# Filling PE's gaps at stage borders in a decoder-layer kernel: k-outer prefix keys, value tiles in the retention's drain, memory block in two homes, last group by pairs of blocks

## The chip, the cores and the metric

One Trainium2 chip, all 8 cores, each running the same program on its own part of the tokens. The metric is the device time of the slowest core in microseconds. The kernel before took 2766.58 us (median of 3 runs, 2766.2 to 2767.73).

## The reference

One layer of a hybrid decoder, D_MODEL 2048. A core owns 1024 prompt tokens (8 tiles of 128 rows, `NOWN`), one tile of sample tokens (index 8), and, if its half of the sequence is the second, it recomputes the retention keys of the 1024 tokens before its own (`NPRE` = 8 tiles, the prefix).

```python
h = x @ w_in                                      # gates | A: u, v | B: q, k, v, g | C: q
va = standardize(gelu(h_v)) * sgu_ln_g + sgu_ln_b  # per group of 256
ya = (gelu(h_u) * (tril(W_s) @ va + b_s)) @ w_proj_a
o, s_fin = retention(rotary(q), rotary(k) * dk**-0.5, v, s0)    # 8 heads
yb = (silu(g) * standardize(o) * ret_gn_g) @ w_proj_b
yc = mem_attend(qm, mem @ w_mem_k, mem @ w_mem_v) @ w_proj_c
x1 = standardize(ALPHA * x + (sum_b sigmoid(gate_b) * y_b) @ w_out) * ln1_g + ln1_b
y  = standardize(ALPHA * x1 + (silu(x1 @ w_g) * (x1 @ w_u)) @ w_d) * ln2_g + ln2_b
```

## The kernel before

PE (TensorE) runs the stages one after the other: prefix keys `k0` (two halves of 512 columns, 8 tiles, 16 matmuls each) and the prefix state product `g0`, which begins at 91.65 us; the retention, software-pipelined over 72 (head, tile) items with 5 more steps in which the pipeline drains, to 632 us; the rows `va` and the memory keys and values `mkv`, to 753 us; memory queries and sample scores, to 827 us; the spatial gate with memory attention, to 930 us; the mix, to 1561 us; the output product, to about 1709 us; the FFN in 4 groups of 11 chunks, each with a down product, to the end. All large weights come by DMAs that GpSimd's (POOL's) program issues in its order, into addresses of one arena whose earlier tenants must be done. PSUM has 8 banks, handed out in rings: a bank is taken once the engine that reads its earlier tile has signalled. ACT evacuates, DVE rotates, normalizes and adds. In the last FFN group DVE adds each down product to the residual rows, takes the statistics, and the rows are scaled and stored.

Of the kernel before, what the change touches and what calls it, by code (L numbers as in the profile page):

```python
# [13 lines left out]
D = 2048  # L14
NPRE = 8
# [53 lines left out]
def build_program(counts, where):  # L69
# [11 lines left out]
    xT_pre = din("xT_pre", [NPRE, 128, 16, 128])  # L81
    x_pre = din("x_pre", [NPRE, 128, D])
# [20 lines left out]
    cst_f = din("cst_f", [128, 17 * 128 * 2 + 16 + 32 + 16 + 64])  # L103
    cst_b = din("cst_b", [128, 128 * 3 + 4 * 128])
# [15 lines left out]
    with contextlib.ExitStack() as es:  # L120
# [33 lines left out]
        xP = bf(R0, 8192).rearrange("p (i k n) -> p i k n", i=NPRE, k=16)  # L154
        WKP = [bf(R0 + 8192 + i * 4096, 4096).rearrange("p (k n) -> p k n", k=16) for i in range(2)]
        xk = [bf(a, 1024) for a in [38128] + [45296 + i * 1024 for i in range(7)]]
        CFP = f32(X0 + 2048, 2048).rearrange("p (w t d) -> p w t d", w=2, t=8)
        Kp = bf(X0 + 4096, 4096).rearrange("p (i n) -> p i n", i=NPRE)
        Gp = bf(B0_, 9216).rearrange("p (h z) -> p h z", h=8)
        kf0 = [f32(T0 + i * 512, 512) for i in range(2)]  # L160
# [35 lines left out]
        WSF = f32(37104, 1024).rearrange("p (w g i) -> p w g i", w=2, g=4)  # L196
        BSB = f32(35568, 1024).rearrange("p (w g i) -> p w g i", w=2, g=4)
        WSB = bf(36592, 512).rearrange("p (w g i) -> p w g i", w=2, g=4)
        vh = [f32(33520 + i * 512, 512) for i in range(4)]
# [10 lines left out]
        kTp = bf(33520, 1024).rearrange("p (k m) -> p k m", k=8)  # L210
        vp = bf(34544, 1024).rearrange("p (t n) -> p t n", t=2)
        kb = bf(32240, 1024).rearrange("p (t n) -> p t n", t=2)
        memT = bf(43248, 2048).rearrange("p (k m) -> p k m", k=16)
        wkp = [bf(a, 4096).rearrange("p (k n) -> p k n", k=16) for a in (21744, 39152, 21744, 28144)]
        mst = [f32(19696 + i * 1024, 1024).rearrange("p (t n) -> p t n", t=2) for i in range(2)]
# [51 lines left out]
        xp_in, xo_in = landing("xp", NPRE), landing("xo", NT)  # L267
        wkp0_in, wkp1_in, xk_in, kp_in = landing("wkpa", 4), sig("wkpb_in", 16), sig("xk_in", 16), sig("kp_in", 16)
# [38 lines left out]
        score_at = {14: 0, 17: 1, 20: 2, 23: 3}  # L307
# [3 lines left out]
        pv_of = {s: (3 * s - 3, 3 * s - 2, 3 * s - 1) for s in range(1, 6)}  # L311
        pv_of[6] = (15,)
# [27 lines left out]
        B_STEPS = len(b_items) + 5  # L340
# [23 lines left out]
        def pe_program(t):  # L364
# [36 lines left out]
            ring_qk, ring_vg, ring_t, ring_o, ring_ds = (  # L401
                banks((0, 1)), banks((2,)), banks((3, 4)), banks((5, 6)), banks((7,)))
            for step in range(B_STEPS):
# [37 lines left out]
                if it:  # L441
# [5 lines left out]
                    if i == NOWN:  # L447
# [6 lines left out]
                        x.then_inc(*sp_mm(h))  # L454
                it = item(step, 1)
# [23 lines left out]
            def va_rows(n):  # L479
                t.wait_ge(*wv_in[n][0])  # L480
                for i in range(NT):
                    p = ring.take(t, "va", (n, i), (va_act, ("g", n, i)))
                    for k in range(16):
                        x = t.matmul(p, xT[:, i, k, :], WV[n][:, k, :], start=k == 0, stop=k == 15)  # L484
                    x.then_inc(*va_mm(n, i))
# [21 lines left out]
            mem_rows(3)  # L507
# [79 lines left out]
            t.wait_ge(*a_pool["vb", VA_LAST])  # L587
# [94 lines left out]
        def act_program(a):  # L682
# [5 lines left out]
            for j in range(16):  # L688
                hf, i = j // 8, j % 8
                a.wait_ge(*k0_mm[hf, i])  # L690
                if j >= 2:
                    a.wait_ge(*rot0[(j - 2) // 8, (j - 2) % 8])
                for q in range(4):
                    x = a.activation(kf0[j % 2][:, q * 128:(q + 1) * 128], bank("k0", hf, i)[:, q * 128:(q + 1) * 128], AF.Copy,
# [19 lines left out]

            cast_s0(0, 0)
            for step in range(B_STEPS):
                it = item(step, 0)
                if it:
# [14 lines left out]
                    if i == 1:  # L733
                        a.wait_ge(*t0_up[h])
                        cast_state(h, 0)
                    if i == NOWN:
                        a.wait_ge(*sp_mm[h])
                        copy(Tall[:, h, :], bank("sp", h)[:, 0:256]).then_inc(*t0_up(h))
                        cast_s0(h, 1)
                    if i == NOWN - 1 and h < 7:  # L740
                        cast_s0(h + 1, 0)
                it = item(step, 1)
                if it:
# [7 lines left out]
                    if it[1] == NOWN:  # L751
# [9 lines left out]
                        copy(qmk_flat[:, 2040:2048], qs[:, 15, :]).then_inc(*qm_act(h))  # L761
                it = item(step, 3)
# [30 lines left out]
            def rows_cast(x):  # L793
                a.wait_ge(*a_pool["vb", x])
# [10 lines left out]
            for x, (n, i) in enumerate(va_items):  # L805
                a.wait_ge(*va_mm[n, i])
                if x >= 4:
                    a.wait_ge(*a_pool["vb", x - 4])
                if x == 12:
                    a.wait_ge(*cvs_out[0])  # L810
                    a.wait_ge(*va_act["vb", 8])
                a.activation(vh[x % 4], bank("va", n, i), AF.Gelu_apprx_tanh).then_inc(*va_act("g", n, i))
# [51 lines left out]
            for s in range(8):  # L864
# [17 lines left out]
                if s == 6:  # L882
# [56 lines left out]
        def dve_program(v):  # L939
# [11 lines left out]

            v.wait_ge(*cfp_in["s"])
# [745 lines left out]
```

## Time and profile before

| | before |
|---|---|
| median of 3 runs | 2766.58 us |
| the profiled execution | 2765.03 us |
| its span, slowest core (all cores 2744.9 to 2763.5) | 2763.5 us |
| PE busy | 2619.3 us (95%) |
| DVE, ACT, POOL busy | 33%, 19%, 11% |
| granted clock of PE, mean per core | 0.982 to 0.984 |
| HBM read and written | 437.91 MB, 29.88 MB |
| chain that ended last | PE 80%, DMA 10%, DVE 4%, issue 3% |

Span is the time from the first to the last instruction of the core. "Busy" counts instructions that compute; a wait "A <- B" is idle time of A that an event of B ended. The chain is followed back from the last instruction to what released each step, so its pieces are those that set the end. The granted clock is the share of full speed that PE was given in a stretch.

### The profile page before, as it was taken

Reading aid. Unit: us, or ns where it says so; the run is one execution under the profiler, and the core shown is the slowest. Engines: PE = TensorE matmul, PEld = TensorE weight load, DVE = VectorE, ACT = ScalarE, POOL = GpSimd, SP = SyncE. Lnnn points to the kernel's source line nnn. Section 1 sums busy time; section 2 is a strip of 40 time slices with the busy share of each in tenths; the row PEclk is TensorE's granted clock in tenths of the full one; section 3 lists DMA queues with packets and bytes.
Section 4 is the critical chain, followed back from the end, with each engine's and each line's share of the span. In section 5 each row is a group of like instructions: output and inputs, shape, how many; then the busy total and the mean of one; then the engine's idle time right before and its main releaser. Section 6 shows DMA issues by size and latency. Waiting matters only on the chain.

```text
span 2763.5 us, 43134 instructions; the slowest of 8 cores (2744.9 to 2763.5 us)
## 1 busy us (share of the span) xinstructions
PE 2619.3 (95%) x15802; PEld 1382.5 (50%) x16048; DVE 899.5 (33%) x1912; ACT 528.7 (19%) x1160; POOL 312.8 (11%) x502
## 2 busy tenths in 40 slices
PE   5999999998698999999999989999999999999996
PEld 2466666663345555545555534554455445545542
DVE  2245656665305322222222248112111211121148
ACT  1334434341116311111111015000000000000011
POOL 2000000014211111101110000000000000010003
PEclk9999999999899999999999999999999999999998
DMA  9965555448696744334433563621641443064323
GB/s 164 185 121 133 134 129 127 123 102 163 116 178 103 122 77 73 50 70 77 77 56 60 97 166 84 127 50 35 111 76 31 82 93 63 16 113 78 61 47 132
DMA packets 72315, 269.56 MB, mean 98 GB/s; under 512 B 8112, under 2 KB 10288, under 8 KB 62256
## 3 DMA queue, kind: packets, MB, share of 16 engines
q0 software_dynamic: 55008, 201.06, 42.8%
q1 hardware_dynamic: 17104, 65.74, 6.9%
q8 instruction: 135, 2.21, 0.3%
q14 instruction: 68, 0.56, 0.1%
HBM read 437.91 MB, written 29.88 MB: 169 GB/s over the span
## 4 chain that ended last, share of the span: by engine, by line
PE 80%; DMA 10%; DVE 4%; issue 3%; ACT 1%; POOL 0%; DVEq 0%; another core or an unknown queue 0%; ACTq 0%; SPq 0%; POOLq 0%
PE ps L669 25%; PE ps L629 23%; PE ps L678 10%; PE ps L445 6%; DMA st_s<-arena 3%; PE ps L413 2%; PE ps L649 2%; PE ps L387 2%; PE ps L397 2%; DMA arena<-x_own 2%; DMA arena<-w_mem 2%; PE ps L583 2%; PE ps L484 1%; DMA arena<-xT_pre 1%; PE ps L518 1%
## 5 line engine op out<-in xcount | busy, mean ns | idle before, releaser
L669 PE MATMUL ps<-arena 128*128 128x512 bf16 (+1 forms) x4145 | 684.3, 325 | 4.2
L629 PE MATMUL ps<-arena 128*128 128x512 bf16 (+1 forms) x3792 | 623.3, 326 | 4.8 <-DMA arena<-w_mix 2.3
L669 PEld LDWEIGHTS ps<-arena 128*128 128x128 bf16 x4224 | 354.7, 98 | 333.3 <-issue 1.4
L629 PEld LDWEIGHTS ps<-arena 128*128 128x128 bf16 x3840 | 322.4, 98 | 305.7 <-issue 4.6
L678 PE MATMUL ps<-arena 128*128 128x512 bf16 x1552 | 340.7, 379 | 1.7
L1248 DVE TENSOR_TENSOR arena<-arena,ps 128x512 bf16<-128x512 f32 x132 | 73.2, 555 | 600.5 <-PE ps L669 597.8
L445 PE MATMUL ps<-arena 128*128 128x512 bf16 x1097 | 254.0, 379 | 2.9
L678 PEld LDWEIGHTS ps<-arena 128*128 128x128 bf16 x1584 | 154.8, 98 | 186.0
L929 ACT ACTIVATE arena<-ps 128x512 f32<-128x512 f32 x132 | 64.8, 491 | 863.6 <-PE ps L669 863.5
L893 ACT ACTIVATE arena<-ps 128x512 f32<-128x512 f32 (+1 forms) x144 | 70.6, 491 | 548.5 <-PE ps L629 547.4
L445 PEld LDWEIGHTS ps<-arena 128*128 128x128 bf16 x1152 | 111.9, 98 | 122.1 <-issue 1.7
L1209 DVE TENSOR_TENSOR arena<-arena,ps 128x512 f32<-128x512 f32 x144 | 98.7, 686 | 193.7 <-PE ps L678 192.0
L684 ACT ACTIVATE arena<-ps 128x256 bf16<-128x256 bf16 (+5 forms) x245 | 118.7, 490 | 135.7 <-PE ps L518 59.9
L1400 POOL DMA_DIRECT2D arena<-w_mix x160 | 84.7, 546 | 493.3 <-PE ps L629 465.9
L649 PE MATMUL ps<-arena 128*128 128x512 bf16 x563 | 128.0, 387 | 11.2 <-DVE arena L1189 10.5
L413 PE MATMUL ps<-arena 128*128 128x256 bf16 x1152 | 137.5, 273 | 0.0
L413 PEld LDWEIGHTS ps<-arena 128*128 128x128 bf16 x1152 | 112.3, 98 | 13.2
L1161 DVE TENSOR_TENSOR arena<-arena,ps 128x512 f32<-128x512 f32 (+1 forms) x48 | 26.6, 554 | 216.6 <-PE ps L629 216.6
L649 PEld LDWEIGHTS ps<-arena 128*128 128x128 bf16 x576 | 56.7, 99 | 80.3 <-issue 16.9
L387 PE MATMUL ps<-arena 128*128 128x512 bf16 x251 | 63.8, 416 | 27.9 <-DMA arena<-xT_pre 18.6
L1402 POOL DMA_DIRECT2D arena<-w_gu x44 | 23.5, 535 | 587.5 <-PE ps L669 432.3
L725 ACT ACTIVATE arena<-ps,arena 128x256 bf16<-128x256 f32 x72 | 34.1, 474 | 275.2 <-PE ps L445 275.2
(155 smaller groups left out, 2048.6 us busy)
## 6 DMA issues: line engine op xcount, KB each, us to landing
arena<-w_gu POOLq DMA_DIRECT2D x88, 512.0 KB, 7.0
arena<-w_mix POOLq DMA_DIRECT2D x160, 256.0 KB, 8.8
arena<-w_ret POOLq DMA_DIRECT2D x8, 3072.0 KB, 26.4
arena<-w_fd POOLq DMA_DIRECT2D x16, 1152.0 KB, 10.9
arena<-state SPq DMA_DIRECT2D x16, 1024.0 KB, 5.1
st_s<-arena SPq DMA_DIRECT2D x16, 1024.0 KB, 7.0
arena<-w_mem POOLq DMA_DIRECT2D x4, 2048.0 KB, 18.8
arena<-ckT POOLq DMA_DIRECT2D x16, 512.0 KB, 17.2
```

The costliest lines, as they stand in the source:

```text
L387: x = t.matmul(p, xP[:, i, k, :], WKP[hf][:, k, :], start=k == 0, stop=k == 15)
L413: x = t.matmul(p[:, 0:256], xT[:, i, k, :], wh[h % 2][:, k, 0:256], start=k == 0, stop=k == 15)
L445: x = t.matmul(p, xT[:, i, k, :], wh[h % 2][:, k, 256:768], start=k == 0, stop=k == 15)
L629: x = t.matmul(over(p, gi) if src is xT else p[:, 0:n], w[:, k % 8, :], toks(src, k, gi), start=k == 0, stop=k == nk - 1)
L649: x = t.matmul(p, mT[:, k, i * 128:(i + 1) * 128], wo_of(n, k), start=k == 0, stop=k == 15)
L669: x = t.matmul(p[:, 0:n], wgu[(2 * c + q) % 6][:, k, :], mT[:, k, o:o + n], start=k == 0, stop=k == 15)
L678: x = t.matmul(p, hT[:, k, i * 128:(i + 1) * 128], wd[ws][k // 9][:, k % 9, :], start=k == 0, stop=k == GC - 1)
L684: return a.activation(dst, src, AF.Copy)
L893: a.activation(sgm[br][:, 0:n], bank("m" + name, m, gi)[:, 0:n], AF.Sigmoid).then_inc(*m_act(name, m, gi))
L1209: v.tensor_tensor(y, y, bank("d", g, n, i), ALU.add).then_inc(*f_dve("d", g, n, i))
L1248: v.tensor_tensor(hT[:, c % GC, o:o + n], sgt[(g * GC * 3 + x) % 3][:, 0:n], bank("fu", c, gi)[:, 0:n], ALU.mult).then_inc(*f_dve("h", c, gi))
L1400: g.dma_start(out=slots[j % NSLOT], in_=w_mix[m, :, 8 * q:8 * q + 8, :]).then_inc(*slot_in[j % NSLOT](m, q))
```

## The change

- Prefix: the keys are computed with k outermost in quarters: all 8 tiles' PSUM banks are open at once, and each quarter of the contraction needs only a quarter of `w_pk` and of `xT_pre`, which is laid out and loaded by quarters; both halves do so, and the second waits for its weights by quarters. `x_pre` comes by column blocks. The rotary tables of the prefix are loaded at half size and behind the fourth load of `xT_pre`. DVE's rotation has 5 instructions in place of 4.
- Retention: ACT casts states behind the copy of the transposed q and k of the step, where it did so ahead of it. In each of the 5 drain steps PE does one tile of `va` (16 matmuls).
- Rows: the bias add moves from POOL into DVE, as two fused passes of two instructions. The first block of `w_mem` is loaded in two parts to two addresses, behind the last rotation; the fourth `mem_rows` goes ahead of the key transposes, and its load is issued one row earlier in POOL's order.
- Spatial gate: the first score products go behind the first unit, sample rows start two steps earlier.
- Last FFN group: for the first three tiles blocks 2 and 3 are done tile by tile; the reciprocal of a tile's deviation and what needs it are done an add later.

```diff
-        score_at = {14: 0, 17: 1, 20: 2, 23: 3}
+        q_units = q_units[0:10] + q_units[12:14] + q_units[10:12] + q_units[14:]
+        score_at = {15: 0, 18: 1, 21: 2, 23: 3}
...
-        pv_of = {s: (3 * s - 3, 3 * s - 2, 3 * s - 1) for s in range(1, 6)}
-        pv_of[6] = (15,)
+        pv_of = {s: (3 * s - 1, 3 * s, 3 * s + 1) for s in range(1, 5)}
+        pv_of.update({0: (0, 1), 5: (14, 15)})
...
-            return ([(n, i) for i in range(3) for n in (0, 1)] + [(n, i) for n in (2, 3) for i in range(3)]
+            return ([(n, i) for i in range(3) for n in (0, 1)] + [(n, i) for i in range(3) for n in (2, 3)]
                     + [(n, i) for i in range(3, NT) for n in range(4)])
...
-            for hf in range(2):
+            first = [ring.take(t, "k0", (0, i), (kf0_ev, (0, i))) for i in range(NPRE)]
+            for kg in range(4):
+                t.wait_ge(*wkp0_in[kg][0])
                 for i in range(NPRE):
-                    t.wait_ge(*xp_in[i][0])
-                    p = ring.take(t, "k0", (hf, i), (kf0_ev, (hf, i)))
-                    for k in range(16):
-                        if i == 0 and hf == 0 and k % 4 == 0:
-                            t.wait_ge(*wkp0_in[k // 4][0])
-                        if i == 0 and hf == 1 and k == 0:
-                            t.wait_ge(*wkp1_in[3])
-                        x = t.matmul(p, xP[:, i, k, :], WKP[hf][:, k, :], start=k == 0, stop=k == 15)
-                    x.then_inc(*k0_mm(hf, i))
+                    if i == 0:
+                        t.wait_ge(*xp_in[kg + 1 if kg else 0][0])
+                    if i == 4 and kg == 0:
+                        t.wait_ge(*xp_in[1][0])
+                    for k in range(4):
+                        x = t.matmul(first[i], xP[:, kg, i, k, :], WKP[0][:, kg * 4 + k, :], start=kg == 0 and k == 0, stop=kg == 3 and k == 3)
+                    if kg == 3:
+                        x.then_inc(*k0_mm(0, i))
+            second = []
+            for kg in range(4):
+                t.wait_ge(*wkp1_in[kg][0])
+                for i in range(NPRE):
+                    if kg == 0:
+                        second.append(ring.take(t, "k0", (1, i), (kf0_ev, (1, i))))
+                    for k in range(kg * 4, kg * 4 + 4):
+                        x = t.matmul(second[i], xP[:, kg, i, k % 4, :], WKP[1][:, k, :], start=k == 0, stop=k == 15)
+                    if kg == 3:
+                        x.then_inc(*k0_mm(1, i))
...
                     p = ring.take(t, "g0", (hf, fb), (g0_ev, (hf, fb)))
+                    if hf == 0 and fb % 4 == 0:
+                        t.wait_ge(*xk_in[fb // 4][0 if fb < 12 else 1])
                     for i in range(NPRE):
-                        if hf == 0 and fb == 0 and i == 0:
-                            t.wait_ge(*xk_in[NPRE - 1])
-                        x = t.matmul(p, xk[i][:, fb * 128:(fb + 1) * 128], Kp[:, i, hf * 512:(hf + 1) * 512],
+                        x = t.matmul(p, xk_of(fb, i), Kp[:, i, hf * 512:(hf + 1) * 512],
                                      start=i == 0, stop=i == NPRE - 1)
...
+                else:
+                    if step == len(b_items):
+                        t.wait_ge(*wv_in[0][0])
+                    va_row(0, step - len(b_items), ring_d)
...
             def mem_rows(j):
-                t.wait_ge(*wkp_in[j][0])
+                t.wait_ge(*wkp_in[j][1 if j == 0 else 0])
                 for mt in range(2):
                     p = ring.take(t, "mkv", (j, mt), (c_dve, ("kv", j, mt)))
                     for k in range(16):
-                        x = t.matmul(p, memT[:, k, mt * 128:(mt + 1) * 128], wkp[j][:, k, :], start=k == 0, stop=k == 15)
+                        x = t.matmul(p, memT[:, k, mt * 128:(mt + 1) * 128], wkp_of(j, k), start=k == 0, stop=k == 15)
                     x.then_inc(*c_pe("mkv", j, mt))
...
-            va_rows(0)
+            for i in range(N_DRAIN, NT):
+                va_row(0, i, ring)
             t.wait_ge(*mem_in[0])
             mem_rows(0)
-            va_rows(1)
+            t.wait_ge(*wv_in[1][0])
+            for i in range(NT):
+                va_row(1, i, ring)
             mem_rows(1)
             mem_rows(2)
+            mem_rows(3)
             t.wait_ge(*c_dve["kv", 1, 1])
             for mt in range(2):
                 p = ring.take(t, "kT", (mt,), (c_act, ("kT", mt))).bitcast(BF16)
                 for c in range(8):
                     x = t.transpose(p[:, c * 128:(c + 1) * 128], kb[:, mt, c * 128:(c + 1) * 128], ident)
                 x.then_inc(*c_pe("kT", mt))
-            mem_rows(3)
...
             for s in range(8):
-                scores(s)
+                if s:
+                    scores(s)
                 t.wait_ge(*wu_in[s % 2][s])
                 u_unit(s, 0)
+                if s == 0:
+                    scores(s)
+                    accv = [banks((6 + n,)).take(t, "cs", (n,), (c_dve if n else c_act, ("cs", n))) for n in range(2)]
                 if s:
                     rows_c(s - 1, 1)
                 u_unit(s, 1)
                 if s == 0:
                     turn_p(NOWN)
                     u_unit(s, 2)
-                    turn_p(s)
                 else:
                     turn_p(s)
                     u_unit(s, 2)
-                if s == 1:
-                    accv = [banks((6 + n,)).take(t, "cs", (n,), (c_dve if n else c_act, ("cs", n))) for n in range(2)]
                 for b in pv_of.get(s, ()):
                     sample_rows(b)
+                if s == 0:
+                    turn_p(s)
                 rows_c(s, 0)
...
+            def v_gelu(x):
+                n, i = va_items[x]
+                a.wait_ge(*va_mm[n, i])
+                if x >= 4:
+                    a.wait_ge(*a_dve["vb", x - 4])
+                if x == 12:
+                    a.wait_ge(*cvs_out[0])
+                    a.wait_ge(*va_act["vb", 8])
+                a.activation(vh[x % 4], bank("va", n, i), AF.Gelu_apprx_tanh).then_inc(*va_act("g", n, i))
...
             cast_s0(0, 0)
             for step in range(B_STEPS):
                 it = item(step, 0)
+                if not it and step - len(b_items) < 4:
+                    v_gelu(step - len(b_items))
...
-                    if i == 1:
-                        a.wait_ge(*t0_up[h])
-                        cast_state(h, 0)
                     if i == NOWN:
                         a.wait_ge(*sp_mm[h])
                         copy(Tall[:, h, :], bank("sp", h)[:, 0:256]).then_inc(*t0_up(h))
-                        cast_s0(h, 1)
-                    if i == NOWN - 1 and h < 7:
-                        cast_s0(h + 1, 0)
                 it = item(step, 1)
                 if it:
...
+                it = item(step, 0)
+                if it:
+                    h, i = it
+                    if i == 1:
+                        a.wait_ge(*t0_up[h])
+                        cast_state(h, 0)
+                    if i == NOWN:
+                        cast_s0(h, 1)
+                    if i == NOWN - 1 and h < 7:
+                        cast_s0(h + 1, 0)
...
-                y, s, n = vh[x % 4], x % 2, va_items[x][0]
+                y, s, (n, i) = vh[x % 4], x % 2, va_items[x]
+                v.wait_ge(*lna_in[0])
+                for q in range(2):
+                    c0 = n * 512 + q * 256
+                    z = v.scalar_tensor_tensor(y[:, q * 256:(q + 1) * 256], y[:, q * 256:(q + 1) * 256], amv[s][:, q, 0:1],
+                                               LNA[:, c0:c0 + 256], ALU.subtract, ALU.mult)
+                z.then_inc(*a_dve("n", x))
+                v.wait_ge(*a_dve["n", x])
                 v.wait_ge(*a_pool["rstd", x])
                 for q in range(2):
-                    yq = y[:, q * 256:(q + 1) * 256]
-                    z = v.tensor_scalar(yq, yq, amv[s][:, q, 0:1], ars[s][:, q:q + 1], ALU.subtract, ALU.mult)
-                z.then_inc(*a_dve("n", x))
-                v.wait_ge(*a_dve["n", x])
-                v.wait_ge(*lna_in[0])
-                v.tensor_tensor(y, y, LNA[:, n * 512:(n + 1) * 512], ALU.mult).then_inc(*a_dve("g", x))
+                    c0 = n * 512 + q * 256
+                    to = y[:, q * 256:(q + 1) * 256] if i == NOWN else vlb[i][:, c0:c0 + 256]
+                    z = v.scalar_tensor_tensor(to, y[:, q * 256:(q + 1) * 256], ars[s][:, q:q + 1],
+                                               LNA[:, 1024 + c0:1280 + c0], ALU.mult, ALU.add)
+                z.then_inc(*a_dve("vb", x))
 
             def mem_kept(j):
                 for mt in range(2):
@@ -1045,7 +1108,7 @@
...
+            def f_rstd(i):
+                ls = fst[i]
                 v.wait_ge(*f_act["sq", i])
                 v.reciprocal(ls[:, 28:29], ls[:, 27:28]).then_inc(*step_())
                 v.wait_ge(*step_.now())
@@ -1249,40 +1316,41 @@
...
-                    if g == NG - 1 and n == 3:
+                    if g < NG - 1:
+                        continue
+                    if (n, i) in ((2, 1), (2, 2)) or (n == 0 and i >= 3):
+                        f_rstd(i - 1)
+                    if (n, i) in ((3, 1), (3, 2)) or (n == 1 and 3 <= i < NOWN):
+                        f_gain(i - 1)
+                    if n == 3:
                         f_norm(i)
-                        if i == 1:
-                            f_gain(0)
-                        if i == 2:
-                            f_gain(1)
-                    if g == NG - 1 and n == 1 and 3 <= i < NOWN:
-                        f_gain(i - 1)
+            f_rstd(NT - 1)
 
 
         def pool_program(g):
...
-            keys_pre(0, 0)
-            x_pre_tile(0)
-            for q in range(1, 4):
+            for q in range(4):
                 keys_pre(0, q)
-            for i in range(1, NPRE):
-                x_pre_tile(i)
+                if q == 0:
+                    g.dma_start(out=xP[:, 0, 0:4, :, :], in_=xT_pre[0, :, 0:4, :, :]).then_inc(*xp_in[0](0))
+                    g.dma_start(out=xP[:, 0, 4:8, :, :], in_=xT_pre[0, :, 4:8, :, :]).then_inc(*xp_in[1](0))
+                else:
+                    g.dma_start(out=xP[:, q, :, :, :], in_=xT_pre[q]).then_inc(*xp_in[q + 1](0))
             for q in range(4):
                 keys_pre(1, q)
-            for i in range(NPRE):
-                g.dma_start(out=xk[i], in_=x_pre[i]).then_inc(*xk_in(i))
+            for q in range(3):
+                g.dma_start(out=xk[q], in_=x_pre[q]).then_inc(*xk_in[q](0))
+            g.dma_start(out=xk3[0], in_=x_pre[3, :, 0:4, :]).then_inc(*xk_in[3](0))
+            g.dma_start(out=xk3[1], in_=x_pre[3, :, 4:8, :]).then_inc(*xk_in[3](1))
             g.dma_start(out=cb, in_=cst_b[:, :]).then_inc(*cb_in(0))
             x_own_tile(NOWN)
             head_all(0)
...
                         g.dma_start(out=memT, in_=memT_d[:, :, :]).then_inc(*mem_in(0))
+                    else:
+                        g.wait_ge(*b_dve["rot", 7, NOWN - 1])
+                        for hf in range(2):
+                            g.dma_start(out=wkp_0[hf], in_=w_mem[0, :, hf * 8:hf * 8 + 8, :]).then_inc(*wkp_in[0](hf))
...
-            g.wait_ge(*s0_out[0][7, 1])
-            mem_load(0)
-            for c in (6, 7):
-                query_load(c)
-
-            def rows_bias(x):
-                n, i = va_items[x]
-                g.wait_ge(*a_dve["g", x])
-                g.tensor_tensor(vh[x % 4] if i == NOWN else vlb[i][:, n * 512:(n + 1) * 512], vh[x % 4],
-                                LNA[:, 1024 + n * 512:1024 + (n + 1) * 512], ALU.add).then_inc(*a_pool("vb", x))
-
             for x in range(len(va_items)):
+                if x == VA_LAST:
+                    g.wait_ge(*va_mm[1, NOWN])
+                    mem_load(3)
                 g.wait_ge(*a_dve["var", x])
                 g.tensor_tensor(ars[x % 2][:, 0:2], atm[x % 2][:, 0:2], halfpow[:, 0:2], ALU.pow).then_inc(*a_pool("rstd", x))
-                if x:
-                    rows_bias(x - 1)
                 if x == 8:
                     g.wait_ge(*va_mm[0, NOWN])
                     mem_load(1)
                 if x == 9:
                     g.wait_ge(*c_pe["mkv", 0, 1])
+                    g.wait_ge(*s0_out[0][7, 1])
                     mem_load(2)
-            g.wait_ge(*va_mm[1, NOWN])
-            mem_load(3)
-            rows_bias(VA_LAST)
+                    for c in (6, 7):
+                        query_load(c)
             g.wait_ge(*c_pe["mkv", 1, 1])
             for c in range(4):
                 query_load(c)
@@ -1360,7 +1422,7 @@
                 g.dma_start(out=vin[b % 5], in_=cvP[b]).then_inc(*v_in[b % 5](b))
 
...
-            s.dma_start(out=CFP[:, 0, :, :], in_=cos_[:, 0:8, :]).then_inc(*cfp_in("c"))
-            s.dma_start(out=CFP[:, 1, :, :], in_=sin_[:, 0:8, :]).then_inc(*cfp_in("s"))
+            s.wait_ge(*xp_in[3][0])
+            s.dma_start(out=CFP, in_=cst_p[:, :, :, :]).then_inc(*cfp_in("s"))
```

## Rows read from the trace of the kernel before

**Rows 1.** Chain that ended last, start us, length us, what; prefix.
```profile
4.33 25.47 DMA arena<-xT_pre
56.83 4.98 another core or an unknown queue
91.65 9.28 PE ps L397 x43
```

**Rows 2.** PE's waits over the whole span: us in total, times, longest us.
```profile
PE ps L492 <- DMA arena<-w_mem: 17.2, 2, 15.6
PE ps L420 <- ACT arena L684: 14.4, 16, 1.1
PE ps L505 <- DVE arena L1042: 7.3, 1, 7.3
```

**Rows 3.** Windows: length, busy us (count) of PE, PEld, DVE, ACT, POOL, clock, DMA, GB/s.
```profile
600.00:680.00 80.00, 68.94 (x357) 34.56 (x362) 44.80 (x137) 19.69 (x48) 23.71 (x30) 0.91 0.65 134
2700.00:2763.00 63.00, 39.99 (x183) 17.99 (x184) 54.33 (x81) 9.59 (x10) 22.63 (x5) 0.86 0.33 134
```

More of the change, by code:

```diff
@@ L80, in build_program @@
     x_smp = din("x_smp", [128, D])
-    xT_pre = din("xT_pre", [NPRE, 128, 16, 128])
-    x_pre = din("x_pre", [NPRE, 128, D])
+    xT_pre = din("xT_pre", [4, 128, NPRE, 4, 128])
+    x_pre = din("x_pre", [4, 128, NPRE, 512])
     w_pk = din("w_pk", [2, 128, 16, 512])
@@ L153, in build_program, with xk_of @@
         Tall = f32(T0, 2048).rearrange("p (h e) -> p h e", h=8)
-        xP = bf(R0, 8192).rearrange("p (i k n) -> p i k n", i=NPRE, k=16)
+        xP = bf(R0, 8192).rearrange("p (g i k n) -> p g i k n", g=4, i=NPRE, k=4)
         WKP = [bf(R0 + 8192 + i * 4096, 4096).rearrange("p (k n) -> p k n", k=16) for i in range(2)]
-        xk = [bf(a, 1024) for a in [38128] + [45296 + i * 1024 for i in range(7)]]
-        CFP = f32(X0 + 2048, 2048).rearrange("p (w t d) -> p w t d", w=2, t=8)
+        xk = [bf(45296 + g * 2048, 2048).rearrange("p (i n) -> p i n", n=512) for g in range(3)]
+        xk3 = [bf(a, 1024).rearrange("p (i n) -> p i n", n=512) for a in (51440, 38128)]
+        def xk_of(fb, i):
+            block = xk[fb // 4][:, i, :] if fb < 12 else xk3[i // 4][:, i % 4, :]
+            return block[:, (fb % 4) * 128:(fb % 4 + 1) * 128]
+        CFP = f32(X0 + 2048, 1024).rearrange("p (w t d) -> p w t d", w=2, t=8)
         Kp = bf(X0 + 4096, 4096).rearrange("p (i n) -> p i n", i=NPRE)
         Gp = bf(B0_, 9216).rearrange("p (h z) -> p h z", h=8)
-        kf0 = [f32(T0 + i * 512, 512) for i in range(2)]
+        kf0 = [f32(B0_ + 4608 + i * 512, 512) for i in range(8)]
         t10, t20 = f32(T0 + 1024, 512), f32(T0 + 1536, 512)
@@ L195, in build_program @@
         LNA = f32(26096, 2048)
[L196 to L199, printed above, removed]
+        WSF = f32(35056, 1024).rearrange("p (w g i) -> p w g i", w=2, g=4)
+        BSB = f32(33520, 1024).rearrange("p (w g i) -> p w g i", w=2, g=4)
+        WSB = bf(34544, 512).rearrange("p (w g i) -> p w g i", w=2, g=4)
+        vh = [f32(36116 + i * 512, 512) for i in range(4)]
         vlb = [bf(47344 + i * 512, 512) for i in range(NT)]
@@ L214, in build_program, with wkp_of @@
         wkp = [bf(a, 4096).rearrange("p (k n) -> p k n", k=16) for a in (21744, 39152, 21744, 28144)]
+        wkp_0 = [bf(a, 2048).rearrange("p (k n) -> p k n", k=8) for a in (45296, 21744)]
+        def wkp_of(j, k):
+            return wkp_0[k // 8][:, k % 8, :] if j == 0 else wkp[j][:, k, :]
         mst = [f32(19696 + i * 1024, 1024).rearrange("p (t n) -> p t n", t=2) for i in range(2)]
@@ L338, in s0_of @@
             return s0[(2 * h + bp // 4) % 3][:, (bp % 4) * 2:(bp % 4) * 2 + 2, :]
[L340 removed]
+        N_DRAIN = 5
+        B_STEPS = len(b_items) + N_DRAIN
         m_groups = (("g0", (4, 5)), ("a", (0,)), ("g1", (6, 7)), ("b", (1, 2)), ("g2", (8, 9)), ("c", (3,)))
@@ L402, in pe_program, with va_row @@
                 banks((0, 1)), banks((2,)), banks((3, 4)), banks((5, 6)), banks((7,)))
+            ring_d = banks((0, 1, 2))
+            def va_row(n, i, ring_):
+                p = ring_.take(t, "va", (n, i), (va_act, ("g", n, i)))
+                for k in range(16):
+                    x = t.matmul(p, xT[:, i, k, :], WV[n][:, k, :], start=k == 0, stop=k == 15)
+                x.then_inc(*va_mm(n, i))
             for step in range(B_STEPS):
@@ L476, in pe_program @@
                     x.then_inc(*ds_mm(*it))
[L479 to L485, printed above, removed]
             def mem_rows(j):
-                t.wait_ge(*wkp_in[j][0])
+                t.wait_ge(*wkp_in[j][1 if j == 0 else 0])
                 for mt in range(2):
@@ L803, in mem_out @@
                     copy(mst[j % 2][:, mt, :], bank("mkv", j, mt)).then_inc(*c_act("ms", j, mt))
[L805 to L812, printed above, removed]
+            for x in range(4, len(va_items)):
+                v_gelu(x)
                 if x == 8:
@@ L950, in rotary, with rotary_pre @@
                 v.tensor_tensor(dst, t1, t2, ALU.add).then_inc(*signal(*key))
+            def rotary_pre(dst, src, i, signal, *key):
+                halves = lambda x: x.rearrange("p (j s d) -> p j s d", j=4, s=2)
+                d4, s4, a4, b4 = halves(dst), halves(src), halves(t10), halves(t20)
+                cos = CFP[:, 0, i:i + 1, :].unsqueeze(1).to_broadcast([128, 4, 2, 64])
+                sin = CFP[:, 1, i:i + 1, :].to_broadcast([128, 4, 64])
+                v.tensor_tensor(a4, s4, cos, ALU.mult)
+                v.tensor_tensor(b4[:, :, 0, :], s4[:, :, 1, :], sin, ALU.mult)
+                v.tensor_tensor(b4[:, :, 1, :], s4[:, :, 0, :], sin, ALU.mult).then_inc(*step_())
+                v.wait_ge(*step_.now())
+                v.tensor_tensor(d4[:, :, 0, :], a4[:, :, 0, :], b4[:, :, 0, :], ALU.subtract)
+                v.tensor_tensor(d4[:, :, 1, :], a4[:, :, 1, :], b4[:, :, 1, :], ALU.add).then_inc(*signal(*key))
             v.wait_ge(*cfp_in["s"])
-            heads = lambda x: x.rearrange("p (j d) -> p j d", j=4)
             for j in range(16):
@@ L1068, in dve_program @@
             mem_kept(1)
-            v.wait_ge(*a_pool["vb", VA_LAST])
+            v.wait_ge(*cvs_out[1])
+            v.wait_ge(*va_act["vb", VA_LAST])
             mem_kept(2)
@@ L1488, in sp_program @@
             s.wait_ge(*bg_tr[7, NOWN - 1])
-            s.dma_start(out=f32(35568, 1024), in_=sgu_bb[0:1, :].partition_broadcast(128)).then_inc(*atab_in("b"))
-            s.dma_start(out=f32(37104, 1024), in_=sgu_wT.rearrange("j w g i -> j (w g i)")).then_inc(*atab_in("w"))
+            s.dma_start(out=f32(33520, 1024), in_=sgu_bb[0:1, :].partition_broadcast(128)).then_inc(*atab_in("b"))
+            s.dma_start(out=f32(35056, 1024), in_=sgu_wT.rearrange("j w g i -> j (w g i)")).then_inc(*atab_in("w"))
             def mem_store(j):
@@ L1622, in rows_up, with pre_up, pre_rows @@
         return np.ascontiguousarray(x.reshape(-1, 128, 16, 128).transpose(0, 3, 2, 1))
+    def pre_up(x):
+        return np.ascontiguousarray(rows_up(x).reshape(NPRE, 128, 4, 4, 128).transpose(2, 1, 0, 3, 4))
+    def pre_rows(x):
+        return np.ascontiguousarray(x.reshape(NPRE, 128, 4, 512).transpose(2, 1, 0, 3))
     mix = [cols(A_(w_proj_a)[0], 128), cols(A_(w_proj_b)[0], 128), cols(A_(w_proj_c)[0], 128),
@@ L1658 @@
         m["x_own"] = np.ascontiguousarray(x_prompt[b, half * 1024:(half + 1) * 1024])
-        m["xT_pre"] = rows_up(x_prompt[b, 0:1024]) if half == 1 else np.zeros((NPRE, 128, 16, 128), f32)
-        m["x_pre"] = np.ascontiguousarray(x_prompt[b, 0:1024]).reshape(NPRE, 128, D) if half == 1 else np.zeros((NPRE, 128, D), f32)
+        m["xT_pre"] = pre_up(x_prompt[b, 0:1024]) if half == 1 else np.zeros((4, 128, NPRE, 4, 128), f32)
+        m["x_pre"] = pre_rows(x_prompt[b, 0:1024]) if half == 1 else np.zeros((4, 128, NPRE, 512), f32)
         m["x_smp"] = np.ascontiguousarray(x_sample[16 * c:16 * c + 16].reshape(128, D))
```

43 lines of the change are left out of this document (21 added, 22 removed).

## Prediction

> PE is busy 95% of the span, so time can only come from its gaps at the stage borders, and from the end, where DVE sets the pace.
>
> Prefix: the first load chain holds PE back for 25.47 us, it waits once more at 56.83, and the state product starts at 91.65 [rows 1]. With k outermost PE can work on each quarter as it lands. The first half's weights and tokens are about 6.3 MB; at the page's 164 to 185 GB/s they are in by 40 us. The last quarter (7 us) and the second half (28 us) then end near 76. I take 13 us off, and the product and the head weights behind it should be ready in time.
>
> Retention: the waits for ACT's copy of q and k are 14.4 us [rows 2]; they fall where state casts stand ahead of that copy, and I take 11 us off.
>
> Drain: PE idles 11.1 us between 600 and 680 [rows 3], nearly all in the drain; value tiles of 3.5 us fill it: 9 us off.
>
> Memory block: 17.2 us for its weights and 7.3 us for DVE [rows 2]. The fourth block's load is issued earlier but still takes about 19 us against 14 us of PE work, so some 7 us stay; with the clock, 0.91 and lower around these gaps, 16 us off. The first scores give 4 more.
>
> End: from 2700 on DVE is busy 54.33 of 63 us and PE 39.99 [rows 3]. DVE stops waiting for ACT's root, and the first three tiles' norms are spread out, so it lags PE less: 5 us off.
>
> The sum is 58 us; loads in the denser middle will turn some 5 us into new waits. That gives 2714 us.
>
> The strongest way to the other side: quarters arrive slower than PE eats them, the clock falls between them, and the memory and key loads, at a DMA share of 0.65 [rows 3], all come later by what PE gains, which gives 2773 us.
>
> I predict 2714 us, between 2701 and 2734; chances: faster 0.95, the same 0.03, slower 0.02.

## The result and the profile after

The changed kernel took 2740.22 us (median of 4 runs) against 2766.39 us for the kernel before on the same chip: ratio 0.9904, 95% interval 0.989 to 0.9917. That is 26.2 us less, half of the 52 us forecast, and the time lies above the forecast range. In six of the seven sets of runs below one further run, in which the cores of one die had a lower granted clock, is 85 to 405 us longer, and the ratios and this table, from which every later comparison is taken, leave it out. The rows below the first two are the experiments, told further down.

| kernel | session | runs, us | median, us | kernel before there, us | less than before, us |
|---|---|---|---|---|---|
| changed | first | 2737.56 to 2742.37 (3) | 2738.1 | 2766.4 | 28.3 |
| changed | second | 2736.62 to 2737.91 (4) | 2737.2 | 2764.3 | 27.1 |
| own store buffer | second | 2730.95 to 2735.37 (3) | 2731.2 | 2764.3 | 33.1 |
| casts ahead again | second | 2739.81 to 2741.07 (4) | 2740.4 | 2764.3 | 23.9 |
| prefix as before | second | 2744.22 to 2746.98 (10) | 2744.5 | 2764.3 | 19.8 |
| drain as before | third | 2741.67 to 2747.22 (3) | 2743.7 | 2762.2 | 18.5 |
| queries behind block | third | 2731.72 to 2735.29 (3) | 2733.5 | 2762.2 | 28.8 |

The changed kernel itself was not run in the third session, so the last two are compared with it across sessions, and each such difference is uncertain by the 2.1 us between the two medians of the kernel before.

The head of the profile before and after, of the slowest cores:

```profile
PE 2619.3 (95%) x15802; PEld 1382.5 (50%) x16048; DVE 899.5 (33%) x1912; ACT 528.7 (19%) x1160; POOL 312.8 (11%) x502
```

```profile
span 2736.0 us, 43364 instructions; the slowest of 8 cores (2717.3 to 2736.0 us)
PE 2619.2 (96%) x16048; PEld 1379.5 (50%) x16048; DVE 900.3 (33%) x1946; ACT 526.7 (19%) x1160; POOL 289.4 (11%) x479
```

PE's busy time looks the same, but it is not: the trace of the slowest core before lacks 246 of PE's 16048 matmul records. On the six cores whose traces hold them all (cores 0, 1, 3, 5, 6 and 7 before, 1, 2, 3, 4, 5 and 7 after) PE is busy 2629.0 us on the mean before and 2618.6 us after, in spans of 2757.3 and 2728.8 us. So about 18 us of the gain are idle time of PE, and about 10 us are shorter matmul time for the same matmuls. The mean granted clock, 0.982 to 0.984 over the cores before, is 0.985 to 0.989 after; how much of the 10 us that explains is not separated here.

Where the time came from is read off the starts of PE's stages. This table was worked out from the traces of all 8 cores: each number is the mean, over the cores, of the start of a stage's first matmul in us, and in the last column of the end of PE's last matmul. The last six rows are the experiments below.

| kernel | state product | retention | last item's q, k | memory block | spatial gate | mix | PE's last end |
|---|---|---|---|---|---|---|---|
| before | 90.3 | 145.6 | 609.7 | 662.6 | 826.7 | 929.2 | 2732.9 |
| changed | 81.4 | 136.6 | 597.8 | 643.2 | 798.1 | 901.2 | 2705.3 |
| changed, second session | 81.9 | 137.2 | 596.9 | 643.0 | 798.3 | 902.0 | 2707.6 |
| prefix as before | 89.8 | 145.1 | 605.9 | 651.7 | 807.0 | 910.4 | 2715.3 |
| casts ahead again | 82.2 | 137.5 | 602.1 | 646.8 | 801.9 | 905.2 | 2710.3 |
| drain as before | 81.6 | 136.8 | 596.8 | 650.2 | 804.3 | 908.2 | 2711.4 |
| own store buffer | 82.2 | 137.5 | 597.8 | 643.4 | 792.0 | 895.2 | 2701.2 |
| queries behind block | 82.4 | 137.7 | 598.1 | 643.9 | 794.7 | 898.3 | 2704.1 |

Taking differences between neighbours, before less after, each of which is time on PE's path, idle or busy: 8.9 us came from the way to the state product, 2.9 us from the retention (464.1 to 461.2), 7.5 us from the drain with the first row of value tiles (52.9 to 45.4), 9.2 us from the way from the memory block to the spatial gate (164.1 to 154.9), and 2.5 us from what follows PE's last end (mean span 2756.5 less 2732.9, and 2726.4 less 2705.3). Between the spatial gate and PE's end nothing moved by more than 1 us.

**Prefix** (answers [rows 1]). Matmuls of the first key half of the changed kernel, from the timeline: start us, length us, line, shape, count, and in brackets the idle time before and what ended it.

```profile
12.92 8.52 PE L403 MATMUL ps<-arena 128*128 128x512 bf16 x32 [12.92 <-DMA arena<-xT_pre]
25.67 8.75 PE L403 MATMUL ps<-arena 128*128 128x512 bf16 x32 [4.23 <-DMA arena<-xT_pre]
35.35 7.07 PE L403 MATMUL ps<-arena 128*128 128x512 bf16 x32 [0.93 <-DMA arena<-xT_pre]
46.38 8.75 PE L403 MATMUL ps<-arena 128*128 128x512 bf16 x32 [3.97 <-DMA arena<-xT_pre]
```

And its chain that ended last, in that stretch:

```profile
5.96 40.29 DMA arena<-xT_pre
46.38 8.75 PE ps L403 x32
55.14 27.63 PE ps L413 x128
82.76 55.25 PE ps L424 x256
```

PE begins earlier and works on every quarter as it lands, but the last quarter lands at 46.38. The chain goes through these loads from 5.96 until then; from there on it is PE alone.

**Waits of PE** (answers [rows 2]) over the whole span of the changed kernel: us in total, times, longest.

```profile
PE ps L523 <- DMA arena<-w_mem: 20.1, 1, 20.1
PE ps L465 <- ACT arena L744: 14.5, 15, 1.1
PE ps L563 <- DMA arena<-ckT: 7.8, 2, 6.5
```

And of the kernel before, two more waits and one line of the timeline:

```profile
PE ps L542 <- ACT arena L840: 3.9, 1, 3.9
PE ps L518 <- DMA arena<-w_mq: 3.6, 2, 1.9
826.24 1.06 PE L529 MATMUL ps<-arena 128*32 128x256 bf16 x32 [0.88 <-DMA arena<-ckT]
```

L523 is the memory block (L492 before), L465 the product of q with the running state, L744 the cast of that state, L563 the sample scores (L529 before), L542 the first scores of the spatial gate and L518 the memory queries before. The 17.2 us for the memory weights (1.6 for the first block, 15.6 for the fourth) are 20.1 us, all for the fourth; the 14.4 us for ACT's copy are 14.5 us for ACT's cast; the 7.3 us for DVE, the 3.9 us for the first scores and the 3.6 us for the query weights are gone; 7.8 us for the sample keys stand where there were 0.9 us.

**Windows** (answers [rows 3]); columns as there, the last one 64 us long.

```profile
600.00:680.00 80.00, 75.32 (x371) 35.45 (x370) 46.54 (x143) 16.73 (x37) 16.23 (x24) 0.98 0.67 138
660.00:720.00 60.00, 39.86 (x186) 17.93 (x184) 30.98 (x92) 7.77 (x14) 13.84 (x21) 0.85 0.82 144
720.00:800.00 80.00, 76.55 (x528) 38.85 (x527) 5.26 (x8) 14.69 (x28) 11.17 (x21) 0.96 1.03 175
2672.00:2736.00 64.00, 43.22 (x201) 19.36 (x198) 52.76 (x80) 9.60 (x10) 22.57 (x5) 0.87 0.30 121
```

PE's idle time between 600 and 680 has fallen from 11.1 to 4.7 us, which is mostly the filled drain. Behind it, from 660 to 720, PE idles 20 us in one piece, and from 720 to 800 the share of the DMA engines is 1.03.

### The profile page after: what moved, and what is told of

Its sections match the earlier page's. It is cut to its first block, busy times and chain, and to the rows that moved or that the text cites. A ratio compares the mean times of both kernels' runs of the same rounds, so it can differ in the third digit from the quotient of the medians.

```text
span 2736.0 us, 43364 instructions; the slowest of 8 cores (2717.3 to 2736.0 us)
## 1 busy us (share of the span) xinstructions
PE 2619.2 (96%) x16048; PEld 1379.5 (50%) x16048; DVE 900.3 (33%) x1946; ACT 526.7 (19%) x1160; POOL 289.4 (11%) x479
## 4 chain that ended last, share of the span: by engine, by line
PE 81%; DMA 11%; issue 3%; DVE 3%; ACT 2%; POOL 1%; DVEq 0%; SPq 0%; ACTq 0%; POOLq 0%
PE ps L706 25%; PE ps L666 23%; PE ps L715 10%; PE ps L480 7%; DMA st_s<-arena 4%; PE ps L448 3%; PE ps L686 3%; DMA arena<-x_own 2%; PE ps L424 2%; PE ps L552 2%; DMA arena<-xT_pre 1%; PE ps L617 1%; PE ps L435 1%; PE ps L413 1%; DMA arena<-ckT 1%
## 5 line engine op out<-in xcount | busy, mean ns | idle before, releaser
L715 PE MATMUL ps<-arena 128*128 128x512 bf16 x1584 | 342.7, 379 | 1.8 <-DMA arena<-w_fd 1.8
L1315 DVE TENSOR_TENSOR arena<-arena,ps 128x512 bf16<-128x512 f32 x132 | 73.2, 554 | 600.5 <-PE ps L706 597.8
L480 PE MATMUL ps<-arena 128*128 128x512 bf16 x1152 | 260.5, 379 | 0.0
L1273 DVE TENSOR_TENSOR arena<-arena,ps 128x512 f32<-128x512 f32 x144 | 98.8, 686 | 194.4 <-PE ps L715 194.3
L686 PE MATMUL ps<-arena 128*128 128x512 bf16 x576 | 129.6, 387 | 11.7 <-DVE arena L1253 11.7
L448 PE MATMUL ps<-arena 128*128 128x256 bf16 x1152 | 137.5, 273 | 0.0
L1386 POOL TENSOR_TENSOR arena<-arena 128x1 f32<-128x1 f32 x72 | 39.6, 550 | 386.3 <-DVE arena L1074 386.2
## 6 DMA issues: line engine op xcount, KB each, us to landing
arena<-ckT POOLq DMA_DIRECT2D x16, 512.0 KB, 19.8
```

The lines of the kernel that those rows point to most:

```text
L448: x = t.matmul(p[:, 0:256], xT[:, i, k, :], wh[h % 2][:, k, 0:256], start=k == 0, stop=k == 15)
L480: x = t.matmul(p, xT[:, i, k, :], wh[h % 2][:, k, 256:768], start=k == 0, stop=k == 15)
L686: x = t.matmul(p, mT[:, k, i * 128:(i + 1) * 128], wo_of(n, k), start=k == 0, stop=k == 15)
L715: x = t.matmul(p, hT[:, k, i * 128:(i + 1) * 128], wd[ws][k // 9][:, k % 9, :], start=k == 0, stop=k == GC - 1)
L1273: v.tensor_tensor(y, y, bank("d", g, n, i), ALU.add).then_inc(*f_dve("d", g, n, i))
L1315: v.tensor_tensor(hT[:, c % GC, o:o + n], sgt[(g * GC * 3 + x) % 3][:, 0:n], bank("fu", c, gi)[:, 0:n], ALU.mult).then_inc(*f_dve("h", c, gi))
```

## What held the fourth memory block back

The trace of the changed kernel, all engines, between 659 and 720 us:

```profile
659.13 0.57 POOL L1388 DMA_DIRECT2D arena<-w_mem  x1
663.52 0.57 POOL L1388 DMA_DIRECT2D arena<-w_mem  x1
664.09 1.06 POOL L1391 DMA_DIRECT2D arena<-w_mq  x2
664.51 0.34 SPq L1561 DMA_DIRECT2D cv_s<-arena  x1
...
683.98 1.57 ACT L760 ACTIVATE arena<-ps 128x512 f32<-128x512 f32 x3 [17.99 <-DMA cv_s<-arena]
...
685.79 13.98 PE L523 MATMUL ps<-arena 128*128 128x512 bf16 x64
...
701.47 0.58 POOL L1388 DMA_DIRECT2D arena<-w_mem  x1
...
719.91 2.72 PE L523 MATMUL ps<-arena 128*128 128x512 bf16 x6 [20.14 <-DMA arena<-w_mem]
```

Read from below. PE waits 20.14 us for the fourth block. Its load was issued at 701.47, though PE had left the buffer (the second half's value weights) at 685.79. POOL's program issues it between the rows' square roots, one per row tile, so it comes no sooner than DVE's rows. DVE's rows were late because ACT stood still for 17.99 us: the gelu of row tile 12 takes the buffer from which row tile 8, the sample rows, is stored to `cv_s`, and that store of 256 KB, issued at 664.51, took 19.3 us to land, behind two memory blocks and two query weights, 5 MB in the buffers, whose loads were issued within 6 us of it. The kernel before has the same stop, 16.57 us long:

```profile
682.56 0.34 SPq L1499 DMA_DIRECT2D cv_s<-arena  x1
...
701.47 1.57 ACT L812 ACTIVATE arena<-ps 128x512 f32<-128x512 f32 x3 [16.57 <-PE ps L484]
...
723.49 0.60 POOL L1316 DMA_DIRECT2D arena<-w_mem  x1
```

The profile puts that wait down to PE, but the gelu waits for the store in that kernel too, and the store took 18.8 us, which ends at the gelu's start. There the load was issued 18.8 us behind PE's leaving the buffer (723.49 less 704.70). The change brought the issue only 3 us nearer.

The Trainium skill, "DMA: Bandwidth & Descriptors", section "Issuing engines are not separate DMA queues", says that DMAs started by ScalarE, SyncE or GpSimd run on the same 16 DMA engines and interleave. The trace agrees: SP's 256 KB took 19.3 us beside POOL's loads; at the end of the kernel, where few loads run, a store of the same size (`y_own`) took 2.1 us on the median.

## The experiments

**The changed kernel again**, as a yardstick.

> The changed kernel, unaltered, on the same chip as the three experiments beside it, as their yardstick. It was 2740.2 us against 2766.4 us before (ratio 0.9904, interval 0.989 to 0.9917). Every theory expects the same again: 2736 to 2744 us.

It took 2737.2 us. On its slowest core PE waits 19.4 us for the memory block and 8.9 us for the sample keys.

**A buffer of its own for the stored rows.** Edit to the changed kernel:

```diff
+        vkeep = f32(38400, 512)
+        def vs_of(x):
+            return vkeep if x == 8 else vh[x % 4]
...
-                if x == 12:
-                    a.wait_ge(*cvs_out[0])
-                    a.wait_ge(*va_act["vb", 8])
...
-                    to = y[:, q * 256:(q + 1) * 256] if i == NOWN else vlb[i][:, c0:c0 + 256]
+                    to = vs_of(x)[:, q * 256:(q + 1) * 256] if i == NOWN else vlb[i][:, c0:c0 + 256]
```

> The changed kernel with one edit: the row tile 8 (sample rows, first half) is normalized into an address of its own, from which it is stored, so ACT's gelu of row 12 needs not wait for that store. In the changed kernel's trace this wait is 18.0 us; the rows behind it come late, POOL, which works in the order of the rows, issues the fourth memory block's load at 701.5 us, 15.7 us after PE's last read of that buffer's earlier tenant (685.8), it lands 18.4 us later, and PE waits 20.1 us. Theory A, the store sets the wait: ACT's wait goes, the load is issued at about 689, PE's wait for it falls to 7 or 8 us, and the kernel takes 9 to 12 us less than the changed one. Theory B, the DMA engines are full there (share of 1.0 from 720 to 800 us), so the load lands and the sample keys land when their bytes have been moved: the wait for the block falls, that for the sample keys, 7.8 us now, grows by as much, and the kernel gains under 4 us. Theory C, PE's wait has nothing to do with the store: the wait stays at 20 us and the time the same.

It took 2731.2 us, 6.0 us less than the changed kernel on the same chip, and the spatial gate starts 6.3 us earlier on the mean. The timeline of its slowest core:

```profile
685.06 13.98 PE L529 MATMUL ps<-arena 128*128 128x512 bf16 x64
687.25 0.58 POOL L1391 DMA_DIRECT2D arena<-w_mem  x1
...
710.22 2.29 PE L529 MATMUL ps<-arena 128*128 128x512 bf16 x5 [11.19 <-DMA arena<-w_mem]
```

ACT's stop is gone, the load is issued 2.2 us behind the end of its tenant in place of 15.7, and PE's wait for it falls to 11.2 us. So the store did set the issue (theory C falls). But the load lands 23 us after its issue where it took 18.4, so only part of the 13.5 us arrives; the 6.0 us lie between what A (9 to 12) and B (under 4) expected.

**Query weights behind the block**, on top of the own buffer:

```diff
                     mem_load(2)
-                    for c in (6, 7):
-                        query_load(c)
...
                     mem_load(3)
+                    for c in (6, 7):
+                        query_load(c)
```

> The kernel with the row tile's own store buffer (2733.3 us), and in it the loads of query weights 6 and 7 (1 MB in the buffers) issued behind the fourth memory block in place of ahead of it. With the buffer alone the block's load is issued at 687.3 us, 2 us behind the end of its tenant, but takes 23 us to land and PE waits 11.2 us for it. Theory A, order: the block lands when what stands ahead of it in the queue has landed; it then lands some 5 us earlier, PE waits about 6 us for it, the query weights are there when it asks for them, and the kernel is 3 to 5 us faster than with the buffer alone. Theory B, bytes: PE needs the block, the query weights and the sample keys one behind the other, and the sum of their bytes sets when the last has landed; the wait for the block falls, those for query weights or sample keys rise by as much, and the time stays within 2 us.

It took 2733.5 us (ratio to before 0.9894, interval 0.9878 to 0.9911), which is 2.2 us more than with the buffer alone, whose runs it overlaps. Waits of PE on its slowest core:

```profile
PE ps L569 <- DMA arena<-ckT: 9.4, 2, 6.9
PE ps L529 <- DMA arena<-w_mem: 7.3, 1, 7.3
PE ps L558 <- DMA arena<-w_mq: 3.9, 2, 2.5
```

With the buffer alone the slowest core had these:

```profile
PE ps L529 <- DMA arena<-w_mem: 11.2, 1, 11.2
PE ps L569 <- DMA arena<-ckT: 9.6, 2, 7.8
```

The wait for the block falls by 3.9 us, one for the query weights of 3.9 us takes its place, and that for the keys stays. From the memory block to the spatial gate PE needs 150.8 us on the mean of the cores, against 148.6 us with the buffer alone. So theory A falls, and the waits moved as theory B expected; the new order gained nothing, and cost some 2 us if anything. The share of the DMA engines from 680 to 800 us is 0.94 in the changed kernel, 1.03 with the buffer alone and 1.00 here, which fits theory B's reason, that the bytes between the memory block and the last sample keys set the pace. One other order was tried, and none with fewer bytes, so that reason is not shown beyond this.

**State casts ahead of the q and k copy again**, as in the kernel before:

```diff
+                    if i == 1:
+                        a.wait_ge(*t0_up[h])
+                        cast_state(h, 0)
                     if i == NOWN:
                         a.wait_ge(*sp_mm[h])
                         copy(Tall[:, h, :], bank("sp", h)[:, 0:256]).then_inc(*t0_up(h))
+                        cast_s0(h, 1)
+                    if i == NOWN - 1 and h < 7:
+                        cast_s0(h + 1, 0)
```

> The changed kernel with ACT's state casts put back ahead of the copy of transposed q and k. In the two traces PE waits 13.2 us in 14 waits for that copy before the change, and 13.5 us in 14 waits for the cast of the running state after it. Theory A, the wait was only passed on, since the 1.91 us casts stand ahead of one of the two in either order: within 1 us of the changed kernel, PE's waits for the copy are back at 13 us and those for the state cast are gone. Theory B, the move is worth the 11 us of the prediction, and other waits on DVE hide them: 8 to 11 us slower. Theory C, half-way: the cores' retention is 2.9 us shorter on average after the change, and all of it comes from this move: 2 to 4 us slower.

It took 2740.4 us, 3.1 us more than the changed kernel, and its runs do not overlap those of the changed kernel in the second session (2739.81 to 2741.07 against 2736.62 to 2737.91 us). Waits of PE on its slowest core, where L455 is the score product and L465 the product with the running state:

```profile
PE ps L455 <- ACT arena L721: 16.4, 16, 2.3
PE ps L465 <- ACT arena L744: 0.9, 1, 0.9
```

Two waits a head stand at the score product with the casts ahead, and at the state product with the casts behind. Two from core 0 of both, casts ahead first and then the changed kernel of the same session:

```profile
194.56 0.22 PE L455 MATMUL ps<-arena 128*128 128x128 bf16 x1 [1.04 <-ACT arena L721]
203.41 0.22 PE L455 MATMUL ps<-arena 128*128 128x128 bf16 x1 [0.84 <-ACT arena L721]
```

```profile
193.68 0.27 PE L465 MATMUL ps<-arena 128*128 128x256 bf16 x1 [1.07 <-ACT arena L744]
202.26 0.27 PE L465 MATMUL ps<-arena 128*128 128x256 bf16 x1 [0.87 <-ACT arena L744]
```

The waits are as long as before. What the move brought is that PE reaches them with less behind it: from the one start of the q and k product to the next, these two steps of a head take 9.05 and 7.33 us with the casts ahead and 8.78 and 7.05 us with them behind, 0.27 us a step, some 4.4 us over the 16 steps. The retention is 3.4 to 4.9 us longer with the casts ahead than in the two traces of the changed kernel. Theory C comes out, and A is right on where the waits went.

**Prefix as before.** All of the prefix in the diff is taken back: k innermost, loads tile by tile, full-size tables, two rotation buffers, the 4-instruction rotation.

> The changed kernel with the prefix of the kernel before: k innermost, tokens and weights loaded tile by tile, full-size rotary tables at the start, two rotation buffers and the 4-instruction rotation. In the traces the state product starts at 82.6 us in place of 91.5, 8.9 us earlier on the mean of the cores. Theory A, PE carries a gain at the start through to the end: 8 to 10 us slower than the changed kernel, that is about a third of the whole gain. Theory B, loads in the middle are what sets the time, and an earlier PE only waits longer for them: 0 to 4 us slower, with a shorter wait for the fourth memory block and the sample keys.

It took 2744.5 us, 7.3 us more than the changed kernel. The state product starts 7.9 us later, the retention as much, and PE ends 7.7 us later on the mean, so a gain at the start goes through to the end, a little below what theory A expected. The wait for the memory block on the slowest core is the same as ever (20.7 us), and that for the sample keys (8.5 us where it was 8.9) as well; theory B falls. A load issued relative to PE's own progress would behave so.

**Drain as before.** The five value tiles leave the drain steps; all nine are done behind it.

```diff
-                else:
-                    if step == len(b_items):
-                        t.wait_ge(*wv_in[0][0])
-                    va_row(0, step - len(b_items), ring_d)
...
-            for i in range(N_DRAIN, NT):
+            t.wait_ge(*wv_in[0][0])
+            for i in range(NT):
                 va_row(0, i, ring)
```

> The changed kernel with the five value tiles taken out of the retention's drain: PE does all nine behind it, as before the change. In the traces the way from the last item's q and k product to the first matmul of the memory block took 53.0 us on the mean of the cores before and 45.4 us after, 7.5 us less. Theory A, filling the drain is worth this to the end: PE idles some 10 us in the drain again and the kernel is 6 to 9 us slower than the changed one (2738 us). Theory B, the loads behind it, above all the fourth memory block and the sample keys, give the time back: 0 to 3 us slower, PE's waits for these loads being shorter by the rest.

It took 2743.7 us (against 2762.2 us before on that chip; ratio 0.9938, interval 0.9918 to 0.9957). That is 6.4 us more than the changed kernel took in the session before, and 8.5 us more if each is compared with the kernel before on its own chip. In the traces the memory block starts 7.2 us later, the spatial gate 6.0 us, and PE ends 3.8 us later than in the changed kernel's second session. On its slowest core PE waits 22.6 us for the memory block and 2.6 us for the sample keys:

```profile
PE ps L519 <- DMA arena<-w_mem: 22.6, 1, 22.6
...
PE ps L560 <- DMA arena<-ckT: 2.6, 1, 2.6
```

The keys are nearly there in time when PE comes later: that wait is 6.3 us shorter on the slowest core. But a wait of 3.0 us for DVE before the memory queries, which the changed kernel does not have, comes back, and by the spatial gate only 1.2 us of the 7.2 are given back. By the times theory A holds (6 to 9 us slower); by the end of PE in this one trace, some 3.8 us reach the end, so the value of the drain is known to a few us only.

## Why the prediction was half right

The main cause of the outcome: PE's gaps at the stage borders were closed in part, and most of what PE gained there reached the end. The changed kernel took 27.1 us less than the kernel before in the session in which most parts were tried (2737.2 against 2764.3 us). With the prefix put back alone it took 7.3 us more, with the state casts put back alone 3.1 us more, and with the value tiles taken out of the drain 6.4 us more (8.5 us if each is compared with the kernel before on its own chip): 17 to 19 us together. The rest lies, by the traces, between the memory block and the spatial gate (9.2 us shorter on the mean of the cores) and behind PE's last matmul (2.5 us); neither part was tried by itself. The parts were put back one at a time, so that they add up is an assumption.

The premise was that only PE's gaps count. It held for about two thirds: on the cores with complete traces PE's idle time fell by 18 us, and its busy time by 10 us, from 2629.0 to 2618.6 us, for the same matmuls. The sizes of the single steps were off as follows.

- **Prefix: forecast 13 us, measured 8.9 in the trace and 7.3 in the time.** The mechanism was right: PE works on each quarter of the contraction as it lands. The landing of the last quarter was mis-sized: the prediction divided some 6.3 MB by 164 to 185 GB/s and had it by about 40 us, and it came at 46.4. And three of the four quarters took 8.5 to 8.75 us in place of 7. They follow waits of 12.9, 4.2 and 4.0 us; the one behind a wait of 0.9 us took 7.07 us. The granted clock was 0.80 in the second and the fourth and 1.00 in the third. In the first, whose clock has no record before 15.9 us, the first 8 matmuls are 0.43 us apart and the others 0.22 us, the two levels of 1.2 and 2.4 GHz.
- **Retention: forecast 11 us for casting the states behind the copy of q and k, measured 2.9 in the trace and 3.1 in the time.** This step failed. It took 14.4 us of waits for that copy as time that would mostly go when the copy came first. ACT has the 1.91 us cast of the sample state in the same step either way, and the next thing PE needs from ACT, the cast of the running state, now stands behind it: 14 waits of 13.2 us became 14 waits of 13.5 us on another line, and 0.27 us a step was all that was won. The sum of a wait is an upper bound; what ends it next has to be read beside it.
- **Drain: forecast 9 us, measured 7.5 in the trace and 6.4 to 8.5 in the time.** The mechanism was right and the size a little high; without the value tiles PE's end came only 3.8 us later in the one trace of that kernel.
- **Memory block and first scores: forecast 16 and 4 us, less some 5 us of new waits, measured 9.2.** This step failed too. It had the fourth block's load issued early enough that some 7 us of the wait for it would stay. PE left the buffer at 685.8 us, but the load was issued 15.7 us later, since POOL issues it in the order of the rows and the rows stood for 18.0 us behind the store of the sample rows. With that store given a buffer of its own, the issue came 2.2 us behind, PE waited 11.2 us in place of about 20, and the kernel took 2731.2 us in place of 2737.2. The DVE wait of 7.3 us, the query weights' 3.6 us, the first scores' 3.9 us and the first block's 1.6 us did go, but the wait for the fourth block grew from 15.6 to 20.1 us and that for the sample keys from 0.9 to 7.8 us. Below that there seems to be a floor of bytes: with the store's buffer and the query weights moved behind the block the waits changed places and the kernel was no faster (2733.5 against 2731.2 us).
- **End: forecast 5 us, measured 2.5.** The forecast had DVE lag PE less if the norms of the first three tiles were spread out. But DVE was not behind PE there: in both kernels it waits for PE at each of its first ten adds of the last group, 10.2 us in all before and 11.1 after, and the lag grows only behind them. At PE's end five adds were still to do before and four after, with DVE busy 19.26 us in the 23 us behind it before and 17.09 in 21 us after. Doing blocks 2 and 3 by tile also made PE wait 1.8 us for down weights at the first product of block 3, which it did not do before. That this order, and not the later reciprocals, took the one add away is not shown.
- **The other side, 2773 us,** in which loads come later by all that PE gains, did not happen: a gain of 7.9 us at the start, with the prefix taken back, came through by 7.3 us, and the wait for the memory block stayed the same.

In DVE's timeline, the work behind PE's end on the slowest core after (L1286 and L1297 are the two passes over the last tiles, L1273 the last add):

```profile
2715.27 3.46 DVE L1286 SCALAR_TENSOR_TENSOR arena<-arena 128x2048 f32<-128x2048 f32 x1
2720.35 2.74 DVE L1297 SCALAR_TENSOR_TENSOR arena<-arena 128x512 f32<-128x512 f32 x4 [0.17 <-DVE arena L1291]
2725.78 0.67 DVE L1273 TENSOR_TENSOR arena<-arena,ps 128x512 f32<-128x512 f32 x1
2727.83 2.35 DVE L1286 SCALAR_TENSOR_TENSOR arena<-arena 128x2048 f32<-128x2048 f32 x1
2730.43 2.74 DVE L1297 SCALAR_TENSOR_TENSOR arena<-arena 128x512 f32<-128x512 f32 x4 [0.17 <-DVE arena L1291]
```

## What to carry to other kernels

A wait in the profile is worth at most its length: before counting it, look at what the waiting engine needs next from the same engine or queue, because a reordering can move the wait there (here 14 waits of 13.2 us became 14 of 13.5). When a load is late, read its issue beside the end of its buffer's tenant; here a 256 KB store and a row order on POOL held a 2 MB load back by 15.7 us, and nothing at the load's own line showed it. Where the DMA engines' share is about 1, another order of the loads may only move the wait from one to the other; the one tried here did so. And compare busy times only between traces that hold the same number of records: 246 missing matmuls hid 10 us here.

## What the runs showed of the hardware

A small store can take as long as the loads beside it: 256 KB took 19.3 us, between loads of 2 MB that took about 18 us each; a store of the same size at the end of the kernel took 2.1 us on the median.

In each pair of cores (0 and 1, 2 and 3, and so on) one core came behind the other, and which one it was changed from run to run. In the profiled execution of the second session's run of the changed kernel, cores 1, 3, 4 and 7 waited 19.4 to 20.6 us for the memory block and the others 12.1 to 13.9 us, and their spans were 2733.4 to 2736.4 us against 2721.1 to 2724.8 us. The metric is set by one of the slower ones. The Trainium skill, "HBM Reference", section "Specifications (TRN2)", says that the two cores of a domain share its bandwidth; the runs show a split within pairs that fits sharing, but none of them shows that it is the memory that is shared unevenly.
